# Squares of five norms and of the layer norms added by pairs in float32 on VectorE ahead of the summing matmuls

**Trace summary.** One profiled execution on the slowest core, in us unless ns is written; L12 is line 12 of the kernel. 1 busy time (PEld: TensorE's weight loads), 2 busy tenths in 40 slices (PEclk: granted clock), 3 DMA queues, 4 the chain that ended last, 5 costly groups with the idle time before them and its releaser, 6 DMA issues.

```text
span 712.0 us, 14321 instructions; the slowest of 8 cores (708.8 to 712.0 us)
## 1 busy us (share of the span) xinstructions
PE 673.0 (95%) x4080; PEld 322.1 (45%) x4080; DVE 434.8 (61%) x821; ACT 330.6 (46%) x582; POOL 49.7 (7%) x97
## 2 busy tenths in 40 slices
PE   0799999999999999999999999899999999999992
PEld 0334444444444444444445445455544455555540
DVE  1473139865677776487753246794567757855676
ACT  2533326553565323758623324454566533235573
POOL 0100001001010011100000001000101001010000
PEclk9999999999999999999999999999999999999997
DMA  8989699447072566965987899954604356371005
GB/s 217 165 161 185 102 172 159 79 62 111 12 112 42 83 89 159 160 156 77 237 141 181 163 227 163 175 77 83 110 12 89 60 113 129 90 120 31 2 30 240
DMA packets 32697, 85.05 MB, mean 119 GB/s; under 512 B 4832, under 2 KB 17632, under 8 KB 31200
## 3 DMA queue, kind: packets, MB, share of 16 engines
q0 software_dynamic: 13392, 45.85, 42.5%
q1 hardware_dynamic: 17216, 27.13, 14.9%
q10 hardware_dynamic: 2016, 11.15, 4.7%
HBM read 107.50 MB, written 11.86 MB: 168 GB/s over the span
## 4 chain that ended last, share of the span: by engine, by line
PE 82%; DMA 7%; DVE 4%; issue 3%; ACT 1%; SPq 1%; DVEq 1%; POOL 0%; ACTq 0%; POOLq 0%
PE bank L514 26%; PE bank L597 17%; PE bank L606 15%; PE bank L622 7%; PE bank L551 4%; PE bank L612 4%; PE bank L523 3%; DMA h<-xp 3%; PE bank L585 2%; PE bank L645 2%; DMA wring<-wts 2%; DMA Z<-glu 1%; SPq L1107 1%; DMA Z<-glu_s 1%; PE bank L632 1%
## 5 line engine op out<-in xcount | busy, mean ns | idle before, releaser
L514 PE MATMUL bank<-rows,wring 128*128 128x512 bf16 (+1 forms) x1256 | 238.5, 346 | 3.5 <-DVE glu L883 1.6
L514 PEld LDWEIGHTS bank<-rows,wring 128*128 128x128 bf16 x1256 | 111.4, 98 | 125.0 <-issue 9.8
L606 PE MATMUL bank<-rows,wring 128*128 128x512 bf16 (+1 forms) x640 | 130.5, 347 | 0.0
L597 PE MATMUL bank<-rows,wring 128*128 128x512 bf16 (+1 forms) x640 | 120.6, 347 | 0.1
L606 PEld LDWEIGHTS bank<-rows,wring 128*128 128x128 bf16 x640 | 58.3, 98 | 62.8
L1072 POOL DMA_DIRECT2D wring<-wts x82 | 43.5, 532 | 595.6 <-PE bank L514 216.1
L966 DVE TENSOR_TENSOR h<-bank,h 128x512 f32<-128x512 f32 (+1 forms) x80 | 47.7, 610 | 57.6 <-PE bank L597 57.1
L597 PEld LDWEIGHTS bank<-rows,wring 128*128 128x128 bf16 x640 | 56.6, 98 | 57.0 <-issue 0.7
L676 ACT ACTIVATE stat<-h 128x512 bf16<-128x512 f32 (+1 forms) x100 | 53.9, 549 | 40.6 <-DVE h L978 35.5
L758 ACT ACTIVATE rows<-h 128x512 bf16<-128x512 f32 (+1 forms) x80 | 43.4, 562 | 59.4 <-DVE h L966 58.5
L972 DVE SCALAR_TENSOR_TENSOR at<-at,bank 128x512 f32<-128x512 f32 (+1 forms) x80 | 48.4, 605 | 28.1 <-ACT at L763 28.1
(11 more groups left out here) (95 smaller groups left out, 583.4 us busy)
## 6 DMA issues: line engine op xcount, KB each, us to landing
wring<-wts POOLq DMA_DIRECT2D x82, 512.0 KB, 7.0
Z<-glu SPq DMA_DIRECT2D x64, 135.0 KB, 6.4
wide<-xp ACTq DMA_DIRECT2D x2, 2048.0 KB, 10.9
y_p<-h ACTq DMA_DIRECT2D x4, 1024.0 KB, 10.8
h<-xp SPq DMA_DIRECT2D x2, 2048.0 KB, 15.7
y_p<-h SPq DMA_DIRECT2D x3, 1024.0 KB, 4.0
Z<-glu_s SPq DMA_DIRECT2D x16, 151.5 KB, 5.4
h<-xp SPq DMA_DIRECT2D x4, 512.0 KB, 11.6
```

The source lines that it names most:

```text
L514: mm = pe.matmul(b[:, 0:T(t)], lhsT=wt(t, chunk, k), rhs=src[:, k, 0:T(t)], start=(k == 0), stop=(k == 7))
L597: mm = pe.matmul(b[:, 0:T(t)], lhsT=wt(t, chunk, k), rhs=yc(t)[:, k, 0:T(t)], start=(k == 0), stop=(k == 7))
L606: mm = pe.matmul(b[:, 0:T(t)], lhsT=wt(t, (f"gate{l}", oc), k), rhs=hb(t)[:, k, 0:T(t)], start=(k == 0), stop=(k == 7))
```

**Starting point.**

| | us |
|---|---|
| kernel before, three runs | 717.18, 784.89, 716.68 (median 717.18) |
| profiled execution, its own time | 713.57 |
| profiled execution, span of the slowest core | 712.0 (cores: 708.8 to 712.0) |
| TensorE busy in that span | 673.0 (95%) |
| VectorE busy | 434.8 (61%), 821 instructions |
| ScalarE busy | 330.6 (46%), 582 instructions |
| TensorE matmuls | 4080 |
| granted TensorE clock, mean | 0.993 |

**Reference program.**

```python
def _rmsnorm(x, g):
    x32 = x.astype(jnp.float32)
    y = x32 * lax.rsqrt(jnp.mean(x32 * x32, axis=-1, keepdims=True) + EPS)
    return (y * g.astype(jnp.float32)).astype(x.dtype)

def _layernorm(x, g, b):
    x32 = x.astype(jnp.float32)
    mu = jnp.mean(x32, axis=-1, keepdims=True)
    var = jnp.mean(jnp.square(x32 - mu), axis=-1, keepdims=True)
    y = (x32 - mu) * lax.rsqrt(var + EPS)
    return (y * g.astype(jnp.float32) + b.astype(jnp.float32)).astype(x.dtype)

# _trunk
for i in range(DEPTH):
    hn = _rmsnorm(h, norm_g[i])
    if i % 2 == 0:
        # 7 projections; mixer A: gated conv of width 3; mixer B:
        glu = b_val * jax.nn.sigmoid(b_gate)
        conv_b, nb_b = _causal_dwconv(buf_b[j], glu, conv_b_w[j])
        conv_b = conv_b + conv_b_bias[j]
        y_b = jax.nn.silu(_layernorm(conv_b, ln_b_gamma[j], ln_b_beta[j])) * jax.nn.silu(b_z)
        out = jnp.einsum('bte,ed->btd', jnp.concatenate([y_a, y_b], axis=-1), w_out_even[j])
    else:
        # 2 projections, windowed means, a map per channel group, output projection
...
    h = h + out
    pe = jnp.einsum('btk,kd->btd', p[i].astype(h.dtype), ple_proj[i])
    h = h + pe * jax.nn.sigmoid(jnp.einsum('btd,de->bte', h, ple_gate[i]))
y = _rmsnorm(h, final_norm_g)
```

**Change tried.** In the five norms (0, 1), (0, 2), (1, 2), (2, 1) and (2, 2) ScalarE writes the squares of two chunks in float32, into the room of chunks 0 to 3 of `stat`; VectorE adds the two and writes the sum in bfloat16 into one of chunks 4 to 7, and the summing matmul runs on that sum, one for two chunks. In norm (1, 2) three pairs are treated so and the last two chunks have matmuls of their own. There is one float32 pair buffer, so the squares of a pair wait for the addition of the pair before. In all layer norms (four prompt tiles and the sample tile) the float32 convolution outputs are added by pairs (two additions for four casts), and their squares likewise (float32 squares, two additions); both sums are then over two chunks, four matmuls for eight. The first norm of each tile, norms (1, 1), (3, 1), (3, 2) and those of the sample tile are as before.

```diff
--- before.py
+++ after.py
@@ -109,14 +109,25 @@
 SLOTS = {"sum": 1, "gate": 10, "map": 4}
 
 
-def direct(t, n):
-
-    return True
+PAIRS = {(0, 1): 4, (2, 1): 4, (0, 2): 4, (1, 2): 3, (2, 2): 4}
+
+
+def paired(t, n, k=0):
+
+
+    return k < 2 * PAIRS.get((t, n), 0)
 
 
 def summed(t, n):
 
-    return list(range(8))
+    return [k for k in range(8) if k % 2 or not paired(t, n, k)]
+
+
+def square_chunk(t, n, k):
+
+    if not paired(t, n):
+        return k
+    return 4 + k // 2 if paired(t, n, k) else (7, 0)[k % 2]
 
 
 OPENING = {0: (("v", 0), ("g", 0)), 1: (("v", 0), ("g", 0), ("z", 0))}
@@ -146,7 +157,9 @@
     elif name == "conv":
         p.put("ACT", e, "xb", t, *rest)
         p.put("ACT", e + 3 * f, "sqb", t, *rest)
-        p.put("DVE", e + 4 * f, "xbb", t, *rest)
+        if rest[0] % 2:
+            p.put("DVE", e + 4 * f, "xbb", t, *rest)
+            p.put("DVE", e + 7 * f, "sqp", t, *rest)
     elif name == "cg":
         p.put("ACT", e, "cgs", t, *rest)
     elif name == "ax":
@@ -195,8 +208,8 @@
 
     f = 1.0 if t < S else 0.5
     p.put("ACT", when, "square", t, n, k)
-    if k in (3, 5) and not direct(t, n):
-        p.put("DVE", when + 4 * f, "add", t, n, k // 4)
+    if k % 2 and paired(t, n, k):
+        p.put("DVE", when + 4 * f, "add", t, n, k)
 
 
 def squares(p, t, when, gap=2.5):
@@ -453,7 +466,17 @@
 
         return stat[0 if (t, n) == (3, 0) else su(t)]
 
+    def whole(t, n, k):
+
+        return squared(t, n)[:, 2 * (k % 2):2 * (k % 2) + 2, 0:T(t)].rearrange("p k t -> p (k t)").bitcast(F32)
+
+    def wholeb(t, j):
+
+        return stat[su(t)][:, 2 + 2 * (j % 2):4 + 2 * (j % 2), 0:T(t)].rearrange("p k t -> p (k t)").bitcast(F32)
+
     def squares_there(t, n, k):
+        if paired(t, n, k):
+            return past("add", (t, n, k))
         return past("sqd" if (t, n) == (0, 0) and k % 2 else "sq", (t, n, k))
 
     def x_there(t, n, k):
@@ -565,25 +588,23 @@
             project(t, ("az", j), ("sza", (t, j)), hn(t), ("az", t, j))
 
         def lnsum(t):
-            for name, first, emptied in (("lm", 0, ("xc", (t, 3))), ("lq", 4, ("lnv", t))):
+            for name, first, emptied in (("lm", 0, ("xc", (t, 3))), ("lq", 6, ("lnv", t))):
                 if t < S:
                     take_sum((name, t), emptied)
                 elif first == 0:
                     take(("ln", S), emptied)
-                for j in range(4):
-                    pe.wait_ge(*past("xbb" if first == 0 else "sqb", (t, j)))
-                    mm = pe.matmul(moment(name, t), lhsT=c512[:], rhs=stat[su(t)][:, first + j, 0:T(t)], start=(j == 0), stop=(j == 3))
+                for j in (1, 3):
+                    pe.wait_ge(*past("xbb" if first == 0 else "sqp", (t, j)))
+                    mm = pe.matmul(moment(name, t), lhsT=c512[:], rhs=stat[su(t)][:, first + j // 2, 0:T(t)], start=(j == 1), stop=(j == 3))
                 mm.then_inc(*up("lnsum", (name, t)))
 
         def sum_(t, n, k):
-            if k == 0:
+            first = k == summed(t, n)[0]
+            if first:
                 take_sum(("ss", t, n), ("ln", (t, n)))
-            if k < 2 and not direct(t, n):
-                pe.wait_ge(*past("add", (t, n, 1)))
-            else:
-                pe.wait_ge(*squares_there(t, n, k))
-            pe.matmul(sbank(("ss", t, n))[:, 0:T(t)], lhsT=onesb[:], rhs=squared(t, n)[:, k, 0:T(t)],
-                      start=(k == 0), stop=(k == 7)).then_inc(*up("psum", (t, n, k)))
+            pe.wait_ge(*squares_there(t, n, k))
+            pe.matmul(sbank(("ss", t, n))[:, 0:T(t)], lhsT=onesb[:], rhs=squared(t, n)[:, square_chunk(t, n, k), 0:T(t)],
+                      start=first, stop=(k == 7)).then_inc(*up("psum", (t, n, k)))
 
         def out(t, l, oc):
             chunk = (f"out{l}", oc)
@@ -673,7 +694,9 @@
             elif t == 3:
                 act.wait_ge(*past("psum", (0, 2, 7)))
             act.wait_ge(*x_there(t, n, k))
-            act.activation(out=squared(t, n)[:, k, 0:T(t)], in_=x_in(t, n)[:, k, 0:T(t)], func=AF.Square).then_inc(*up("sq", (t, n, k)))
+            if paired(t, n) and k > 1:
+                act.wait_ge(*past("add", (t, n, (k - 2) | 1)))
+            act.activation(out=whole(t, n, k) if paired(t, n, k) else squared(t, n)[:, square_chunk(t, n, k), 0:T(t)], in_=x_in(t, n)[:, k, 0:T(t)], func=AF.Square).then_inc(*up("sq", (t, n, k)))
 
         def logexp():
             act.preload_act_table_set(LOGEXP)
@@ -715,7 +738,9 @@
 
         def sqb(t, j):
             act.wait_ge(*past("pconv", (t, j)))
-            act.activation(out=stat[su(t)][:, 4 + j, 0:T(t)], in_=bank(("conv", t, j))[:, 0:T(t)], func=AF.Square, bias=pa[:, j, 3:4]).then_inc(*up("sqb", (t, j)))
+            if j > 1:
+                act.wait_ge(*past("sqp", (t, 1)))
+            act.activation(out=wholeb(t, j), in_=bank(("conv", t, j))[:, 0:T(t)], func=AF.Square, bias=pa[:, j, 3:4]).then_inc(*up("sqb", (t, j)))
 
         def cgs(t, j):
             x = take(("cg", t, j), ("cx", (t, j)))
@@ -853,12 +878,9 @@
             dve.tensor_tensor(out=wconv[:, j].rearrange("p m q c -> p (m q) c"), in0=csts[:, 0:32].unsqueeze(1).broadcast_to([128, 32, 32]),
                               in1=wcvs[:, 32 * j:32 * j + 32].unsqueeze(2).broadcast_to([128, 32, 32]), op=ALU.mult).then_inc(*up("wconv", j))
 
-        def add(t, n, i):
-            x = squared(t, n)
-            dve.wait_ge(*past("sq", (t, n, 5 if i else 3)))
-            if i:
-                dve.wait_ge(*past("add", (t, n, 0)))
-            dve.tensor_tensor(out=x[:, 0:2, 0:T(t)], in0=x[:, 0:2, 0:T(t)], in1=x[:, 2 + 2 * i:4 + 2 * i, 0:T(t)], op=ALU.add).then_inc(*up("add", (t, n, i)))
+        def add(t, n, k):
+            dve.wait_ge(*past("sq", (t, n, k)))
+            dve.tensor_tensor(out=squared(t, n)[:, 4 + k // 2, 0:T(t)], in0=whole(t, n, 0), in1=whole(t, n, 1), op=ALU.add).then_inc(*up("add", (t, n, k)))
 
         def glu_(t, j):
             x, b, row = at[c.where("at", ("th", t, j))], bank(("v", t, j)), glu_row(t, j)
@@ -885,7 +907,11 @@
 
         def xbb(t, j):
             dve.wait_ge(*past("xb", (t, j)))
-            dve.tensor_copy(out=stat[su(t)][:, j, 0:T(t)], in_=xb(t, j)).then_inc(*up("xbb", (t, j)))
+            dve.tensor_tensor(out=stat[su(t)][:, j // 2, 0:T(t)], in0=xb(t, j - 1), in1=xb(t, j), op=ALU.add).then_inc(*up("xbb", (t, j)))
+
+        def sqp(t, j):
+            dve.wait_ge(*past("sqb", (t, j)))
+            dve.tensor_tensor(out=stat[su(t)][:, 6 + j // 2, 0:T(t)], in0=wholeb(t, 0), in1=wholeb(t, 1), op=ALU.add).then_inc(*up("sqp", (t, j)))
 
         def cx_(t, j):
             row = cx_row(t, j)
@@ -937,7 +963,7 @@
             dve.scalar_tensor_tensor(out=x[:, 0:T(t)], in0=moment("lq", t), scalar=EPS, in1=x[:, 0:T(t)], op0=ALU.add, op1=ALU.subtract).then_inc(*up("lnv", t))
 
         def xc(t, j):
-            dve.wait_ge(*past("xbb", (t, j)))
+            dve.wait_ge(*past("xbb", (t, j | 1)))
             dve.wait_ge(*past("m2", t))
             dve.tensor_tensor(out=xb(t, j), in0=xb(t, j), in1=moment("lm", t), op=ALU.subtract).then_inc(*up("xc", (t, j)))
 
@@ -959,7 +985,7 @@
             if l == 0:
                 dve.wait_ge(*(past(f"again{t}", t) if t in (2, 3) else x_there(t, 0, oc)))
                 if t not in (2, 3):
-                    dve.wait_ge(*squares_there(t, 0, oc))
+                    dve.wait_ge(*past("sqd" if t == 0 and oc % 2 else "sq", (t, 0, oc)))
             else:
                 dve.wait_ge(*past("hend", (t, 0, oc)))
                 dve.wait_ge(*past("sq", (t, 1, oc)))
@@ -1045,7 +1071,7 @@
             dve.scalar_tensor_tensor(out=yc(t)[:, m, 0:T(t)], in0=bank(("map", t, m))[:, 0:T(t)], scalar=pb[:, m, 3:4], in1=yc(t)[:, m, 0:T(t)],
                                      op0=ALU.mult, op1=ALU.mult).then_inc(*up("yc", (t, m)))
 
-        stages = {"scale": scale, "dsquare": dsquare, "wc": wc, "add": add, "glu": glu_, "xbb": xbb, "cx": cx_, "a0": a0, "a1": a1, "a2": a2, "ya0": ya0, "ya": ya, "lnv": lnv,
+        stages = {"scale": scale, "dsquare": dsquare, "wc": wc, "add": add, "glu": glu_, "xbb": xbb, "sqp": sqp, "cx": cx_, "a0": a0, "a1": a1, "a2": a2, "ya0": ya0, "ya": ya, "lnv": lnv,
                   "xc": xc, "xn": xn, "yb": yb, "hmid": hmid, "gp": gp, "hend": hend, "window": window, "pd": pd, "yc": yc_}
         dve.memset(onesb[:], 1.0)
         dve.memset(c512[:], 1.0 / 512.0)
```

**Predicted.** The prediction took TensorE to bound the kernel where the change acts: 717.2 us less 7.8 us of removed matmuls plus 1.5 us given back for additions and buffer waits makes 710.9 us, range 707.8 to 715.8 us.

**After the run.** Run time stayed within half a per cent, up by 0.37%.

The changed kernel took 719.16 us (median of 20 runs) against 716.21 us for the kernel before, run beside it. The ratio is 1.0037 with an interval of 1.0022 to 1.0052, which is 2.65 us more: under 2 per cent, but a loss clear of noise. The forecast was 710.9 us from 717.2 us.

What follows compares the result with a forecast made beforehand.

Steps and rivals of the forecast that it cites:

- TensorE as what bounds the kernel where the change acts: Three stretches with changed norms and layer norms: TensorE busy throughout, so removed matmuls save 7.8 us, all on the path.
- The matmul's price: 35 removed 512-column matmuls in norms and layer norms: 0.215 us each, from VectorE's residual-add spacing, 7.5 us.
- The additions' price: VectorE: 19 norm additions and 8 layer-norm square additions at about 0.69 us each, 18.6 us.
- some 18: Net us added on VectorE, with 16 casts (6.8 us) becoming 8 adds (5.5 us); called off the path but for latency.
- What the additions cost the path: About nine places: closing additions and ScalarE's wait for the one float32 buffer give back 1.5 us, some tenths each.
- The strongest way to the other side: Single buffer ties ScalarE to VectorE, gate results late, six banks fill; TensorE stalls 1.2 us at nine places, 11 us: 720 us.
- A reading ahead of it: TensorE's waits before summing matmuls: most (8.8 and 7.3 us) taken as first loads and last norm, untouched by the change.

**Why the prediction was wrong.**

**TensorE as what bounds the kernel where the change acts, so that 7.8 us of matmuls are "all on the path".** This step failed. It was read from shares: busy in 110.00 of 110 us and 45.00 of 45. TensorE has queued work in the gate stages (the ends of the layers, where each chunk's gate is applied), but the norm that closes in them is led up to by another chain: gate result, tanh on ScalarE, product and residual update on VectorE, square on ScalarE, sum, root (ScalarE's, on the sum), and the scaled rows that later work needs. In the kernel before, that chain kept up by a hair: the root of tile 2's last norm began at 684.24 us, right where a table load of 1.28 us ended that stood behind the last squares, and the eight summing matmuls of 1.89 us ended 0.6 us ahead of it, at 683.66. Fewer of them bring that root no closer. With the 35 wide and four narrow matmuls left out of the kernel before and nothing put in their place, the time fell by 3.7 us (ratio 0.9949, 0.9934 to 0.9964), not by 7.8. The two norms of tile 2 gave about 0.1 us each where 0.86 each was forecast, and the layer norms of the second half 0.4 of 2.0 us; there TensorE's wait for a bank that VectorE empties grew from 0.2 to 1.3 us on every core.

**The matmul's price.** 0.215 us each, from the spacing of VectorE's updates, came out wherever TensorE sets the pace: the first two layer norms gave 0.86 us for four matmuls each, and tile 0's and 1's last norms 1.5 us for seven when only the matmuls were taken out.

**The additions' price.** Forecast 0.69 us each, measured 0.688. By these prices their net is 17.3 us and not "some 18", and VectorE's busy time rose by 13.6 us only, since instructions that follow each other without a wait overlap in the record: an addition at 677.73 us took 0.69, and the update behind it began at 678.34.

**What the additions cost the path.** Forecast 1.5 us for all nine places; this is the term that was mis-sized most. Against the kernel with the same matmuls left out and no additions the change is 1.0037/0.9949 = 1.0088, 6.3 us. The forecast was off by 9 us, and 4.8 of them are here, 4.1 in the matmuls that gave nothing. By the places of ScalarE's instructions the additions cost some 1.7 us in each of tile 2's two norms (four additions each), 2.2 us for the seven of tile 0's and 1's last norms, and 0.5 us for the four of tile 0's second norm. They were called off the path since VectorE had 277 us idle. Some of that idle time is in the gate stages, 15 of the 45 us from 650 to 695, but much of it lies where VectorE waits for ScalarE, which loads tables (2.00 us in one piece ahead of 671.7). Behind it VectorE has a backlog, which it works off at one product and update in 1.46 us, faster than TensorE's 2.16 us, and it is just done when the norm closes: from 675 to 684 us it was busy 7.72 of 9.00 us. An addition for every two chunks makes it 1.8 us a chunk (two chunks measured 3.64 us), and the chain ends later: the root of tile 2's last norm began 0.46 us later although TensorE was there 1.3 us earlier. From there to the end VectorE sets the pace in both kernels: the next norm's root follows 16.2 us behind in each, and TensorE's last summing matmul waits 1.57 us for the last square.

**The strongest way to the other side.** It named the single float32 buffer, ScalarE's results late, full banks and stalls of TensorE, 720 us. The size was near (719.16) by luck, as the mechanism was another: with a second buffer, so that ScalarE need not wait for the last addition, the kernel was as slow (1.0039 against 1.0037 of the kernel before). A reading ahead of it was off as well, though nothing hung on it: TensorE's two long waits before summing matmuls (8.8 and 7.3 us) were both in the first norm of the span, at 8.8 and 16.6 us, and the last norm's was 1.57 us.

**The main cause, stated outright:** the norms' additions lie on the path of the gate stages, because each holds VectorE 0.69 us between the updates that feed the norm's own squares and its root. Within the last gate stage alone, from a table load to tile 2's root, the kernel before took 14.39 us, the same with the matmuls left out, and the change 16.13 us, on all eight cores within 0.02 us. Cut to 16 columns (0.17 us), with order and waits as they are, the kernel took 0.9959 of the time before instead of 1.0037, 5.6 us less. (This kernel leaves the even chunks' squares out of the sums, save 16 columns.) The norms' part alone made the kernel slower by 4.7 us (1.0066, 1.0049 to 1.0083), the layer norms' part alone faster by 1.9 us (0.9973, 0.9962 to 0.9983). About half of the additions' harm is their place: put one residual update later in VectorE's order, with two buffers so that ScalarE need not wait, the kernel was as fast as before (0.9998, 0.9987 to 1.0009). The layer norms' additions do less harm. Two of them replace four casts of 0.425 us, 5.5 against 6.8 us on VectorE for the sums, with 5.5 us more for the squares, and they stand outside the gate stages; which of the two counts was not tested apart.

The range, 707.8 to 715.8 us, was too narrow for the same reason: it left no room for a chain other than TensorE's in the gate stages, and took 7.8 us of saved matmuls as sure.

Of the layer norms' shortfall in the second half (1.6 us with the matmuls left out) the wait for VectorE's bank explains 1.1 us. How much of the rest is due to the arrival of the shifted rows by DMA stays open: waits for those rows at some 445 us differed from core to core, from none to 2.1 us in the kernel before and from none to 3.65 us in the change.

**What to carry to other kernels.**

Work moved from TensorE to VectorE is paid at the stage's own chain, not from VectorE's idle time over the span: look up, for the norm or sum in question, what releases its last operand and what the root behind it waits for. If that is a square, a residual update or a table load, fewer summing matmuls save nothing there (0.1 us at each of tile 2's two norms), and every addition in between costs a good part of its own length (0.44 of 0.69 us there). Over the span TensorE was busy 95 per cent of the time and VectorE 61, and 9.8 us of VectorE's time still cost 5.6 us. The page "Perfetto Trace Analysis" of the Trainium skill takes VectorE's share of busy time as the measure of how contended it is (Identifying the Most-Contended Engine) and warns, under Optimization Strategy, that kernels can have several regimes; the second is what this trace shows, with TensorE's gates setting the pace up to a norm's close and VectorE behind it. Where a chain of this kind must take one more operation, put it behind the operation that the next link waits for: that alone was worth 2.9 us here, with two buffers.

**What the hardware showed that was not expected.**

On the slowest core of the profile of the change the wait for the shifted rows lasted 3.65 us, and right after it the granted clock was at its lower level for a short stretch, 0.50 from 450 to 452 us (core 5; busy us of each engine, clock, DMA share, GB/s):

```profile
440.00:449.00 9.00, 5.35 (x47) 2.65 (x48) 9.00 (x18) 6.62 (x10) 0.53 (x1) 1.00 1.04 230
449.00:453.00 4.00, 4.00 (x58) 2.05 (x47) 3.06 (x8) 1.99 (x5) 0.00 (x0) 0.57 1.00 292
453.00:460.00 7.00, 7.00 (x46) 3.70 (x45) 2.66 (x6) 1.36 (x3) 0.00 (x0) 1.00 0.72 104
```

At 0.57 of the clock, those 4 us held some 2.3 us of work. That core ended 4.3 us above the median of the eight (718.0 against 713.7 us), and as the metric is the slowest core, such a wait counts in full. The comparison of kernels by stages above uses medians of the cores and does not rest on it.
